# Start of a decoder-layer kernel: table and x in one transfer, squares on the GpSimd engine, and a plainer order of the first weight chunks

## Chip, cores, metric

The kernel runs on all 8 cores of one Trainium2 chip. Each core computes 64 of the 512 tokens and reads all the weights. There is no exchange between cores. The metric is the device time in microseconds of the slowest core.

## What is computed

One decoder layer in float32. This case concerns only its beginning, the first half-step FFN:

```python
h = rms_norm(x, ffn1_norm)                                  # x: 512 tokens x 1024
x = x + 0.5 * (silu(h @ w_gate) * (h @ w_up)) @ w_down      # w_gate, w_up: 1024 x 2816
# rms_norm(x, g) = x * rsqrt(mean(x * x) + 1e-6) * g
```

Behind it follow an input projection, causal mean pooling, sliding-window attention over 128 tokens, an output projection, a second such FFN, and a gated per-layer embedding.

## The kernel before

**Tokens and weights.** A core works on 192 tokens (64 of its own and the 128 in front of them, `TOK`). x lies transposed in SBUF, `x_t[128, 8, 192]`: 128 channels on the partitions, 8 tiles k of channels, 192 tokens. The weights come as one stream of chunks of 128 x 1024 float32 (512 KB), in the order of their use, through the queue of SyncE (SP), which issues them in a fixed order and waits for `w_used` once its ring of 34 slots (and some more) is full. In the first FFN a chunk is one tile of 128 hidden units of gate or up: 8 stationary blocks of 128 x 128.

**Split operands.** Each weight chunk and each tile of x is split in two numbers of the type float32r: `hi` is the value rounded, `lo` is the rest. ScalarE (ACT) makes `hi` of a chunk (L400) and of x times the gain (L415). VectorE (DVE) makes `lo` of a chunk, raw minus `hi` (L584), and of x (`h_lo`, L590). Per block k TensorE (PE) does a hi matmul (L790: `hi` of the weights against hi and lo of x, 384 columns) and a lo matmul (L792: `lo` of the weights against hi of x, 192 columns), both adding up in one PSUM bank. `gate_up_pass(c, part)` does this for a whole chunk: part 0 is the hi matmuls alone, part 1 the lo ones alone, no part does both block by block.

**The start.** SP issues the table of gains and sinks (L354), the first half of x (L355), the first half of chunk 0 (L356), the second half of x (L357), the second half of chunk 0 (L358), and then the other chunks (L350). ACT rounds tiles 0 to 3 of x, the first half of chunk 0 (L418), tiles 4 to 7 of x, then chunk 1, squares half of x (L423), chunk 2, squares the other half, chunks 3 and 4. DVE makes `h_lo` of the 8 tiles, and between them rounds the second half of chunk 0 (L597). Then it makes `lo` of chunks 0 to 2, adds up the squares in three steps (L602 to L604, 768, 384 and 192 elements a partition), and makes `lo` of chunks 3 and 4. PE begins with 17 small matmuls on `ones` (`keep_warm`, L804; each is two instructions in the trace), then does chunk 0 hi with one such filler between its blocks, chunk 1 hi, chunks 0 and 1 lo, chunk 2 hi, chunk 2 lo, the sum of squares over the partitions (L832), and from chunk 3 on whole chunks. The root mean square (`rstd1`) is only needed for what comes out of PSUM, on DVE (L616). GpSimd (POOL) does three memsets at the start, and nothing more until three additions (L380) at the end of the first FFN.

From chunk 3 on each pair of chunks goes through ACT (L431), DVE (L611, L616), ACT (L438), DVE (L620), ACT (L441) and DVE (L623), and ACT and DVE split the chunks ahead in between.

Of the kernel before, what the change touches and what calls it, by code (L numbers as in the profile page):

```python
# [44 lines left out]
WARM_UP = 17  # L45
# [75 lines left out]
TABLE = SINK + QP  # L121

# [12 lines left out]
def layer(nc, weights, x_in, table_in, consts_in, out):  # L135
    es = ExitStack()
    with es:
# [7 lines left out]
        table = sb("table", [P, TABLE])  # L145
# [38 lines left out]
        x_t = at("x_t", [P, KD, TOK], x_at)  # L184
# [54 lines left out]
        x_loaded = [sem(f"x_loaded{i}") for i in range(2)]  # L239
        table_loaded, consts_loaded = sem("table_loaded"), sem("consts_loaded")  # L240
# [3 lines left out]
        first_loaded, first_hi = sem("first_loaded"), sem("first_hi")  # L244
# [98 lines left out]
        def _(sp):  # L343
# [8 lines left out]
            first_chunk = weights[0:P * CHUNK].rearrange("(p n) -> p n", p=P)  # L352

            sp.dma_start(table[:], table_in).then_inc(table_loaded, 16)  # L354
            sp.dma_start(x_t[:, 0:HALF, :], x_in[:, 0:HALF, :]).then_inc(x_loaded[0], 16)  # L355
            sp.dma_start(raw[0][:, 0:COLS], first_chunk[:, 0:COLS]).then_inc(first_loaded, 16)  # L356
            sp.dma_start(x_t[:, HALF:KD, :], x_in[:, HALF:KD, :]).then_inc(x_loaded[1], 16)  # L357
            sp.dma_start(raw[0][:, COLS:], first_chunk[:, COLS:]).then_inc(raw_loaded[0], 16)  # L358
            for c, n, when in LOADS[1:]:
                if c == RAW_SLOTS:  # L360
                    sp.dma_start(consts[:], consts_in).then_inc(consts_loaded, 16)
                load(c, n, when)
# [21 lines left out]
        def _(act):  # L384
# [26 lines left out]
            act.wait_ge(table_loaded, 16)  # L411
            for part in range(2):
                act.wait_ge(x_loaded[part], 16)
                for k in range(part * HALF, (part + 1) * HALF):
                    nc.scalar.activation(h[:, k, 0, :], x_t[:, k, :], ACT.Copy, scale=gain(GAIN1 + k)).then_inc(h1_hi, 1)  # L415
                if part == 0:
                    act.wait_ge(first_loaded, 16)
                    nc.scalar.activation(hi[0][:, 0:COLS], raw[0][:, 0:COLS], ACT.Copy).then_inc(first_hi, 1)  # L418
            rounded[0] = 1
            for part in range(2):  # L420
                round_to(2 + part)
                cols = slice(part * HALF, (part + 1) * HALF)
                nc.scalar.activation(x_sq[:, cols, :], x_t[:, cols, :], ACT.Square).then_inc(x_squared, 1)  # L423
# [146 lines left out]
        def _(dve):  # L570
# [9 lines left out]
            def lo_to(n):  # L580

                for c in range(split[0], min(n, C_MIX)):
                    dve.wait_ge(*((w_hi_act, c) if c else (first_hi, 2)))
# [192 lines left out]
        def _(pe):  # L776
# [447 lines left out]
```

## Time and profile before

| | us |
|---|---|
| median of 3 runs | 275.05 (274.39 to 275.06) |
| time of the profiled execution | 275.15 |
| its span, slowest core (core 6) | 273.3 |
| spans of the other seven cores | 269.7 to 271.1 |
| PE busy in that span | 265.2 (97%) |
| DVE busy | 143.7 (53%) |
| ACT busy | 127.5 (47%) |
| POOL busy | 2.9 (1%) |

The time of an execution is 1.85 us more than the span of its slowest core. All times of instructions below are from the start of the span of their core. Matmuls are pipelined, so that busy times of neighbours overlap; what a matmul costs is read from the starts. The granted clock is given as a share of full speed: 1.00 is 2.4 GHz, 0.50 is 1.2 GHz.

### The profile page before, as it was taken

What the parts mean: (1) busy time and instruction counts of PE and PEld (TensorE: products, weight loads), DVE (VectorE), ACT (ScalarE), POOL (GpSimd) and SP (SyncE); (2) the same over time, 40 slices, a digit from 0 to 9 for tenths busy, and PEclk for the clock granted to TensorE, in tenths of its full rate; (3) what the DMA queues carried; (4) which work ended last, traced back from release to release, by engine and by line L of the source; (5) the groups of instructions that cost most, each with busy time, mean ns of one, the idle gap of its engine ahead of it and who ended that gap; (6) DMA issues with size and microseconds to landing.
All of it is one profiled execution on the core that took longest, in us unless ns stands there. A gap on an engine that the chain in (4) does not pass through costs nothing.

```text
span 273.3 us, 4439 instructions; the slowest of 8 cores (269.7 to 273.3 us)
## 1 busy us (share of the span) xinstructions
PE 265.2 (97%) x1819; PEld 218.2 (80%) x1819; DVE 143.7 (53%) x240; ACT 127.5 (47%) x224; POOL 2.9 (1%) x11
## 2 busy tenths in 40 slices
PE   8799999999999999999999999999999999999992
PEld 8799999999999999999999995657533334766672
DVE  0798999989898989885555435362420101000012
ACT  1796777676766667684444133553212110300031
POOL 0000000000000000000000020000000000000000
PEclk9999999999999999999999999999999999999999
DMA  5999999999999999999999999999999999999701
GB/s 97 368 323 354 338 344 349 343 340 343 300 328 336 339 332 345 345 340 344 339 342 348 334 319 345 324 330 327 352 341 345 345 342 334 337 333 329 258 2 38
DMA packets 15187, 85.93 MB, mean 314 GB/s; under 512 B 1856, under 2 KB 2240, under 8 KB 7104
## 3 DMA queue, kind: packets, MB, share of 16 engines
q1 hardware_dynamic: 15168, 85.66, 93.0%
q8 instruction: 14, 0.23, 0.4%
q14 instruction: 5, 0.04, 0.0%
HBM read 85.39 MB, written 0.26 MB: 313 GB/s over the span
## 4 chain that ended last, share of the span: by engine, by line
PE 88%; DVE 4%; DMA 3%; ACT 2%; SPq 1%; issue 0%; DVEq 0%
PE bank L790 35%; PE bank L863 33%; PE bank L792 16%; DMA twice<-in_weights 3%; DVE lo L584 2%; PE bank L797 2%; ACT hi L400 1%; PE bank L965 1%; PE bank L941 0%; DVE gate_up L611 0%; DVE gate_up L616 0%; PE bank L984 0%; PE bank L979 0%; PE bank L974 0%; DVE x_sq L602 0%
## 5 line engine op out<-in xcount | busy, mean ns | idle before, releaser
L790 PE MATMUL bank<-h,hi 128*128 128x384 f32 x352 | 101.7, 365 | 1.5 <-ACT hi L418 1.2
L584 DVE TENSOR_TENSOR lo<-twice,hi 128x1024 fp32r<-128x1024 f32 x66 | 80.1, 1222 | 15.7 <-ACT hi L400 15.4
L792 PE MATMUL bank<-h,lo 128*128 128x192 f32 x352 | 85.5, 253 | 0.0
L400 ACT ACTIVATE hi<-twice 128x1024 fp32r<-128x1024 f32 x65 | 68.0, 1051 | 17.3 <-PE bank L792 16.4
L790 PEld LDWEIGHTS bank<-h,hi 128*128 128x128 f32 x352 | 65.8, 188 | 2.1 <-ACT hi L418 1.4
L792 PEld LDWEIGHTS bank<-h,lo 128*128 128x128 f32 x352 | 65.6, 191 | 0.0
L863 PE MATMUL bank<-twice,h_f 128*64 128x512 f32 (+5 forms) x278 | 53.1, 475 | 0.0
L790 PE MATMUL bank<-act,hi 128*128 128x384 f32 x176 | 51.1, 364 | 0.0
L792 PE MATMUL bank<-act,lo 128*128 128x192 f32 x176 | 44.3, 252 | 0.0
L863 PEld LDWEIGHTS bank<-twice,h_f 128*64 128x64 f32 (+1 forms) x278 | 24.5, 143 | 20.7 <-issue 18.2
L792 PEld LDWEIGHTS bank<-act,lo 128*128 128x128 f32 x176 | 33.6, 191 | 0.0
L790 PEld LDWEIGHTS bank<-act,hi 128*128 128x128 f32 x176 | 33.0, 188 | 0.0
L759 DVE SCALAR_TENSOR_TENSOR act_nat<-bank,stat,gate_s 128x512 f32<-128x512 f32 (+1 forms) x3 | 2.1, 707 | 33.7 <-PE bank L863 33.7
L431 ACT ACTIVATE part_lo<-bank 128x384 f32<-128x384 f32 x22 | 10.7, 486 | 15.2 <-PE bank L792 15.2
L611 DVE TENSOR_TENSOR gate_up<-bank,part_lo 128x384 f32<-128x384 f32 x22 | 12.2, 556 | 7.0 <-ACT part_lo L431 7.0
L863 PE MATMUL bank<-twice,act 128*64 128x256 f32 x128 | 14.9, 380 | 0.0
L616 DVE TENSOR_TENSOR gate_up<-gate_up,rstd 128x384 f32<-128x384 f32 x22 | 12.3, 559 | 3.1
L863 PE MATMUL bank<-raw,h_f 128*64 128x512 f32 (+3 forms) x90 | 13.9, 433 | 0.0
L438 ACT ACTIVATE silu<-gate_up 128x192 f32<-128x192 f32 x22 | 8.0, 364 | 10.5 <-DVE gate_up L616 10.5
L863 PEld LDWEIGHTS bank<-twice,act 128*64 128x64 f32 x128 | 9.1, 137 | 4.7 <-issue 0.2
L554 ACT ACTIVATE gate_s<-bank,stat 128x512 f32<-128x512 f32 (+1 forms) x3 | 2.0, 651 | 21.2 <-PE bank L863 21.2
L804 PE MATMUL bank<-ones 128*128 128x128 f32 x48 | 9.7, 364 | 1.4 <-POOL stat L374 1.1
(139 smaller groups left out, 163.0 us busy)
## 6 DMA issues: line engine op xcount, KB each, us to landing
twice<-in_weights SPq DMA_DIRECT2D x63, 1024.0 KB, 23.1
raw<-in_weights SPq DMA_DIRECT2D x22, 512.0 KB, 15.0
twice<-in_weights SPq DMA_DIRECT2D x11, 512.0 KB, 13.1
x_t<-in_x SPq DMA_DIRECT2D x2, 384.0 KB, 6.8
consts<-in_consts SPq DMA_DIRECT2D x1, 672.0 KB, 36.1
twice<-in_weights SPq DMA_DIRECT2D x2, 256.0 KB, 7.2
out<-x_nat SPq DMA_DIRECT2D x2, 64.0 KB, 2.0
out<-x_nat SPq DMA_DIRECT2D x4, 32.0 KB, 1.9
```

Source lines behind the costliest of these rows:

```text
L400: nc.scalar.activation(hi_slot(c)[:], raw[SLOT[c]], ACT.Copy).then_inc(w_hi_act, 1)
L431: nc.scalar.activation(part_lo[:], psum[:, 2 * b:2 * b + 2, TOK:2 * TOK], ACT.Copy).then_inc(gu_copied, 1)
L438: nc.scalar.activation(silu[:], gate_up[:, 0, :], ACT.Silu).then_inc(silu_done, 1)
L584: nc.vector.tensor_tensor(lo[SLOT[c]][:], raw[SLOT[c]], f32(hi_slot(c)[:]), ALU.subtract)\
L611: link(nc.vector.tensor_tensor(gate_up[:], psum[:, 2 * b:2 * b + 2, 0:TOK], part_lo[:], ALU.add))
L616: nc.vector.tensor_tensor(gate_up[:], gate_up[:], rstd1[:].unsqueeze(1).broadcast_to([P, 2, TOK]), ALU.mult).then_inc(gu_scaled, 1)
L790: ins = nc.tensor.matmul(dst[:, 0:2 * TOK], w[0], x.rearrange("p a t -> p (a t)"), start=first, stop=False)
L792: ins = nc.tensor.matmul(dst[:, 0:TOK], w[1], x[:, 0, :], start=False, stop=last)
L797: return nc.tensor.transpose(dst, src, ident[rows, rows])
L804: nc.tensor.matmul(bank[7][:, 0:P], ones[:], ones[:], start=True, stop=True)
L863: return nc.tensor.matmul(dst, x, raw[SLOT[c]][:, col:col + n], start=first, stop=last)
L965: ins = nc.tensor.matmul(pv[rows, :], v_f[0:keys, n, rows], p[:, two, rows], start=n == 0, stop=n == 1)
```

## The change

Six edits, all of them in the first 20 us of the kernel:

- The table lies in front of x in one buffer, `table_x`, with rows of 56 + 8 x 192 = 1592 words (6368 bytes), and one DMA brings both. Chunk 0 comes whole, behind it, as any other chunk. SP issues two DMAs where it issued five.
- ACT waits for the whole of x, rounds its 8 tiles, then waits for chunk 0 and rounds its first half. Its two squares are gone.
- DVE makes `h_lo` of all 8 tiles, then rounds the second half of chunk 0 (on a semaphore of its own, `last_hi`), then makes `lo` of chunks 0 to 4. Its three additions are gone.
- POOL waits for x, squares it in two instructions of 768 elements a partition, and adds the squares up in three, of 768, 384 and 192.
- PE does chunks 0, 1 and 2 each as hi pass and then lo pass, one chunk after the other, without fillers in chunk 0.
- `WARM_UP` is 20 and not 17.

```diff
-WARM_UP = 17
+WARM_UP = 20
...
+TABLE_ROOM = 56
...
-        table = sb("table", [P, TABLE])
...
+        table_at = region(TABLE_ROOM)
         x_at, h_at = region(KD * TOK), region(2 * KD * TOK)
+        table_x = at("table_x", [P, TABLE_ROOM + KD * TOK], table_at)
+        table, x_t = table_x[:, 0:TABLE], table_x[:, TABLE_ROOM:].rearrange("p (k t) -> p k t", k=KD)
...
-            sp.dma_start(table[:], table_in).then_inc(table_loaded, 16)
-            sp.dma_start(x_t[:, 0:HALF, :], x_in[:, 0:HALF, :]).then_inc(x_loaded[0], 16)
-            sp.dma_start(raw[0][:, 0:COLS], first_chunk[:, 0:COLS]).then_inc(first_loaded, 16)
-            sp.dma_start(x_t[:, HALF:KD, :], x_in[:, HALF:KD, :]).then_inc(x_loaded[1], 16)
-            sp.dma_start(raw[0][:, COLS:], first_chunk[:, COLS:]).then_inc(raw_loaded[0], 16)
-            for c, n, when in LOADS[1:]:
+            sp.dma_start(table_x[:], x_in).then_inc(x_loaded, 16)
+            for c, n, when in LOADS:
...
+            def sum_squares(dst, a, b):
+
+                return nc.gpsimd.tensor_tensor(dst, a, b, ALU.add)
+
+            pool.wait_ge(x_loaded, 16)
+            for part in range(2):
+                cols = slice(part * HALF, (part + 1) * HALF)
+                nc.gpsimd.tensor_tensor(x_sq[:, cols, :], x_t[:, cols, :], x_t[:, cols, :], ALU.mult).then_inc(x_squared, 1)
+            pool.wait_ge(x_squared, 2)
+            sum_squares(x_sq[:, 0:4, :], x_sq[:, 0:4, :], x_sq[:, 4:8, :]).then_inc(x_squared, 1)
+            pool.wait_ge(x_squared, 3)
+            sum_squares(x_sq[:, 0:2, :], x_sq[:, 0:2, :], x_sq[:, 2:4, :]).then_inc(x_squared, 1)
+            pool.wait_ge(x_squared, 4)
+            sum_squares(sq_sum[:], x_sq[:, 0, :], x_sq[:, 1, :]).then_inc(sq_summed, 1)
...
-            act.wait_ge(table_loaded, 16)
-            for part in range(2):
-                act.wait_ge(x_loaded[part], 16)
-                for k in range(part * HALF, (part + 1) * HALF):
-                    nc.scalar.activation(h[:, k, 0, :], x_t[:, k, :], ACT.Copy, scale=gain(GAIN1 + k)).then_inc(h1_hi, 1)
-                if part == 0:
-                    act.wait_ge(first_loaded, 16)
-                    nc.scalar.activation(hi[0][:, 0:COLS], raw[0][:, 0:COLS], ACT.Copy).then_inc(first_hi, 1)
+            act.wait_ge(x_loaded, 16)
+            for k in range(KD):
+                nc.scalar.activation(h[:, k, 0, :], x_t[:, k, :], ACT.Copy, scale=gain(GAIN1 + k)).then_inc(h1_hi, 1)
+            act.wait_ge(raw_loaded[0], 16)
+            nc.scalar.activation(hi[0][:, 0:COLS], raw[0][:, 0:COLS], ACT.Copy).then_inc(first_hi, 1)
             rounded[0] = 1
-            for part in range(2):
-                round_to(2 + part)
-                cols = slice(part * HALF, (part + 1) * HALF)
-                nc.scalar.activation(x_sq[:, cols, :], x_t[:, cols, :], ACT.Square).then_inc(x_squared, 1)
             round_to(5)
...
             for k in range(KD):
-                if k == HALF + 1:
-                    dve.wait_ge(first_hi, 1)
-                    dve.wait_ge(raw_loaded[0], 16)
-                    nc.vector.tensor_copy(hi[0][:, COLS:], raw[0][:, COLS:]).then_inc(first_hi, 1)
                 dve.wait_ge(h1_hi, k + 1)
                 h_lo(k, GAIN1).then_inc(h1_ready, 1)
-            lo_to(3)
-            dve.wait_ge(x_squared, 2)
-            link(nc.vector.tensor_tensor(x_sq[:, 0:4, :], x_sq[:, 0:4, :], x_sq[:, 4:8, :], ALU.add))
-            link(nc.vector.tensor_tensor(x_sq[:, 0:2, :], x_sq[:, 0:2, :], x_sq[:, 2:4, :], ALU.add))
-            nc.vector.tensor_tensor(sq_sum[:], x_sq[:, 0, :], x_sq[:, 1, :], ALU.add).then_inc(sq_summed, 1)
+            dve.wait_ge(raw_loaded[0], 16)
+            nc.vector.tensor_copy(hi[0][:, COLS:], raw[0][:, COLS:]).then_inc(last_hi, 1)
             lo_to(5)
...
                     if c == 0 and part == 0:
-                        pe.wait_ge(first_hi, k // HALF + 1)
+                        if k % HALF == 0:
+                            pe.wait_ge((first_hi, last_hi)[k // HALF], 1)
                         pe.wait_ge(h1_ready, k + 1)
-                        if k:
-                            keep_warm(1)
...
-            gate_up_pass(0, 0)
-            pe.wait_ge(w_hi_act, 1)
-            gate_up_pass(1, 0)
-            for c in range(2):
+            for c in range(HI_FIRST):
+                if c:
+                    pe.wait_ge(w_hi_act, c)
+                gate_up_pass(c, 0)
                 wait_chunk(c)
                 gate_up_pass(c, 1)
-            pe.wait_ge(w_hi_act, 2)
-            gate_up_pass(2, 0)
-            wait_chunk(2)
-            gate_up_pass(2, 1)
             pe.wait_ge(sq_summed, 1)
```

## Rows read from the trace of the kernel before

**Rows 1.** The page: head, and the chain that ended last, by engine.
```profile
span 273.3 us, 4439 instructions; the slowest of 8 cores (269.7 to 273.3 us)
...
PE 88%; DVE 4%; DMA 3%; ACT 2%; SPq 1%; issue 0%; DVEq 0%
```

**Rows 2.** The list of cores: span and mean granted clock of core 0.
```profile
core 0: 270.7 us, clock 0.997
```

**Rows 3.** L611, once a pair of chunks, on core 0 and core 6: ns min/median/max, first and last start.
```profile
L611 DVE TENSOR_TENSOR gate_up<-bank,part_lo x22: 548/557/558, 19.8 to 113.6; 128x384 f32<-128x384 f32 x22
...
L611 DVE TENSOR_TENSOR gate_up<-bank,part_lo x22: 548/557/558, 19.8 to 115.2; 128x384 f32<-128x384 f32 x22
```

**Rows 4.** Timeline of core 6 to chunk 6: start, us, engine, instruction, count, [idle before, releaser].
```profile
0.74 0.39 SPq L354 DMA_DIRECT2D table<-in_table  x1
...
1.18 0.42 SPq L355 DMA_DIRECT2D x_t<-in_x  x1
...
7.24 1.49 ACT L415 ACTIVATE h<-x_t,table 128x192 fp32r<-128x192 f32 x4 [5.22 <-DMA x_t<-in_x]
7.73 1.45 DVE L590 SCALAR_TENSOR_TENSOR h<-x_t,table,h 128x192 fp32r<-128x192 f32 x4 [7.73 <-ACT h L415]
8.63 0.61 ACT L418 ACTIVATE hi<-twice 128x512 fp32r<-128x512 f32 x1
...
9.30 0.44 PE L790 MATMUL bank<-h,hi 128*128 128x384 f32 x1 [1.22 <-ACT hi L418]
...
9.72 0.42 PE L790 MATMUL bank<-h,hi 128*128 128x384 f32 x1
...
9.85 1.49 ACT L415 ACTIVATE h<-x_t,table 128x192 fp32r<-128x192 f32 x4 [0.60 <-DMA x_t<-in_x]
...
10.71 0.43 DVE L597 CAST hi<-twice 128x512 fp32r<-128x512 f32 x1
...
12.04 3.69 DVE L584 TENSOR_TENSOR lo<-twice,hi 128x1024 fp32r<-128x1024 f32 x3
...
16.12 1.59 PE L790 MATMUL bank<-h,hi 128*128 128x384 f32 x8
...
17.54 1.03 PE L792 MATMUL bank<-h,lo 128*128 128x192 f32 x8
...
18.41 0.51 PE L832 MATMUL bank<-sq_sum,ones 128*128 128x192 f32 x2
...
18.77 0.44 PE L790 MATMUL bank<-h,hi 128*128 128x384 f32 x1
...
25.73 0.25 PE L792 MATMUL bank<-h,lo 128*128 128x192 f32 x1
...
26.30 0.42 PE L790 MATMUL bank<-h,hi 128*128 128x384 f32 x1 [0.32 <-DVE lo L584]
```

**Rows 5.** The same timeline: the warm-up on PE, and the first of DVE's three additions.
```profile
1.11 6.96 PE L804 MATMUL bank<-ones 128*128 128x128 f32 x34 [1.11 <-POOL stat L374]
...
15.65 0.95 DVE L602 TENSOR_TENSOR x_sq<-x_sq 128x768 f32<-128x768 f32 x1
```

**Rows 6.** Core 6, 6 to 8 us: busy us by engine, clock, DMA share, GB/s.
```profile
6.00:8.00 2.00, 2.00 (x13) 1.88 (x12) 0.27 (x1) 0.76 (x3) 0.00 (x0) 1.00 0.95 299
```

**Rows 7.** Two cores whose PE idled: core 2 (timeline and two stretches), then core 7.
```profile
9.53 0.44 PE L790 MATMUL bank<-h,hi 128*128 128x384 f32 x1 [1.81 <-ACT hi L418]
...
10.00:12.00 2.00, 2.00 (x10) 2.00 (x10) 1.62 (x5) 1.62 (x5) 0.00 (x0) 0.50 1.01 374
12.00:14.00 2.00, 2.00 (x13) 2.00 (x11) 2.00 (x3) 2.00 (x3) 0.00 (x0) 0.67 1.04 350
...
9.97 0.44 PE L790 MATMUL bank<-h,hi 128*128 128x384 f32 x1 [2.95 <-ACT hi L418]
```

**Rows 8.** POOL's additions on core 6, one instruction's ns and the group's place, and DVE beside.
```profile
L380 POOL TENSOR_TENSOR sq_sum<-sq_sum,x_sq x3: 595/598/604, 161.6 to 163.1; 128x192 f32<-128x192 f32 x3
...
161.74 0.36 DVE L634 SCALAR_TENSOR_TENSOR x_t<-bank,x_t 128x192 f32<-128x192 f32 x1
```

More of the change, by code:

```diff
@@ L132, with layer @@
 HALO, LATER, OWNS = slice(0, P), slice(OWN, OWN + P), slice(P, TOK)
-def layer(nc, weights, x_in, table_in, consts_in, out):
+def layer(nc, weights, x_in, consts_in, out):
     es = ExitStack()
@@ L182, in layer @@
         hi = [at(f"hi{i}", [P, CHUNK], hi_at + 4 * CHUNK * i, F32R) for i in range(HI_SLOTS)]
-        x_t = at("x_t", [P, KD, TOK], x_at)
         h = at("h", [P, KD, 2, TOK], h_at, F32R)
@@ L238, in layer @@
         raw_loaded = [sem(f"raw_loaded{i}") for i in range(len(ring))]
-        x_loaded = [sem(f"x_loaded{i}") for i in range(2)]
-        table_loaded, consts_loaded = sem("table_loaded"), sem("consts_loaded")
+        x_loaded = sem("x_loaded")
+        consts_loaded = sem("consts_loaded")
         memsets, mask_rounded = sem("memsets"), sem("mask_rounded")
@@ L243, in layer @@
         h1_hi, h1_ready = sem("h1_hi"), sem("h1_ready")
-        first_loaded, first_hi = sem("first_loaded"), sem("first_hi")
+        first_hi, last_hi = sem("first_hi"), sem("last_hi")
         x_squared, sq_summed, stat1_done, rstd1_ready = (
@@ L350, in load @@
                 sp.dma_start(dst, src).then_inc(raw_loaded[SIGNAL[c]], 16)
-            first_chunk = weights[0:P * CHUNK].rearrange("(p n) -> p n", p=P)
-            sp.dma_start(table[:], table_in).then_inc(table_loaded, 16)
-            sp.dma_start(x_t[:, 0:HALF, :], x_in[:, 0:HALF, :]).then_inc(x_loaded[0], 16)
-            sp.dma_start(raw[0][:, 0:COLS], first_chunk[:, 0:COLS]).then_inc(first_loaded, 16)
-            sp.dma_start(x_t[:, HALF:KD, :], x_in[:, HALF:KD, :]).then_inc(x_loaded[1], 16)
-            sp.dma_start(raw[0][:, COLS:], first_chunk[:, COLS:]).then_inc(raw_loaded[0], 16)
-            for c, n, when in LOADS[1:]:
+            sp.dma_start(table_x[:], x_in).then_inc(x_loaded, 16)
+            for c, n, when in LOADS:
                 if c == RAW_SLOTS:
@@ L582, in lo_to @@
                 for c in range(split[0], min(n, C_MIX)):
-                    dve.wait_ge(*((w_hi_act, c) if c else (first_hi, 2)))
+                    if c:
+                        dve.wait_ge(w_hi_act, c)
+                    else:
+                        dve.wait_ge(first_hi, 1)
+                        dve.wait_ge(last_hi, 1)
                     nc.vector.tensor_tensor(lo[SLOT[c]][:], raw[SLOT[c]], f32(hi_slot(c)[:]), ALU.subtract)\
@@ L819, in gate_up_pass @@
                     ins.then_inc(w_used, 1)
-            gate_up_pass(0, 0)
-            pe.wait_ge(w_hi_act, 1)
-            gate_up_pass(1, 0)
-            for c in range(2):
+            for c in range(HI_FIRST):
+                if c:
+                    pe.wait_ge(w_hi_act, c)
+                gate_up_pass(c, 0)
                 wait_chunk(c)
                 gate_up_pass(c, 1)
-            pe.wait_ge(w_hi_act, 2)
-            gate_up_pass(2, 0)
-            wait_chunk(2)
-            gate_up_pass(2, 1)
             pe.wait_ge(sq_summed, 1)
@@ L1194 @@
     weights = weight_stream(a)
+    table = small_table(a)
     eye = np.eye(P, dtype=np.float32)
@@ L1197 @@
         "in_weights": weights,
-        "in_table": small_table(a),
     }
@@ L1208 @@
             **shared,
-            "in_x": np.ascontiguousarray(local.reshape(TOK, KD, P).transpose(2, 1, 0)),
+            "in_x": np.concatenate([table, np.zeros((P, TABLE_ROOM - TABLE), np.float32),
+                                    local.reshape(TOK, KD, P).transpose(2, 1, 0).reshape(P, -1)], 1),
             "in_consts": np.concatenate([
@@ L1217, in dram @@
         return nc.dram_tensor(name, v.shape, F32, kind="ExternalInput").ap()
-    ins = [dram(n) for n in ("in_weights", "in_x", "in_table", "in_consts")]
+    ins = [dram(n) for n in ("in_weights", "in_x", "in_consts")]
     out = nc.dram_tensor("out", [OWN, D], F32, kind="ExternalOutput").ap()
```

## The prediction, made before the changed kernel was run

> **What bounds the kernel now.** I read the head of the page and the chain that ended last first [rows 1]: 88% of the chain is PE, 4% DVE, 3% DMA. From chunk 6 on PE never waits long enough to be listed, so a change in the first 20 us moves the end by exactly as much as it moves the moment from which PE runs without a stop. The timeline of the slowest core, 6, gives that moment [rows 4]: after the first hi matmul at 9.30 PE works through chunks 0 to 5, and then sits 0.32 us for DVE's `lo` of chunk 6, which begins at 26.30. That 26.30 is the mark against which I compare; what lies behind it is not touched. The profiled execution took 275.15 us, 273.3 of them the span of core 6 and 1.85 around it, and is 0.1 us above the median of the runs (275.05). I work from 275.15.
>
> The list of cores shows something a reader should not pass over: core 6 takes 273.3 us [rows 1] and core 0 270.7, at a granted clock of 0.997 [rows 2]. Both start their first L611 at 19.8, but the last of the 22 comes at 115.2 on core 6 and at 113.6 on core 0 [rows 3]: core 6 is 1.7% slower pair by pair all through the first FFN. So the metric is the time of a core in this slow pace. The trace shows no cause. I assume that one core keeps it after the change.
>
> **The moment when x is there, X.** Now ACT starts on the first half of x at 7.24 and on the second at 9.85 [rows 4]. After the change nothing starts before the whole block of 128 x 6368 = 815 kB has landed. Two ways to its time on core 6: by 9.85 the queue had brought table, x and the first half of chunk 0, 1074 kB; the new block is 259 kB less, which at 299 GB/s [rows 6] is 0.87 us, and it is issued at 0.74, where the table was, while x's first issue is at 1.18, 0.44 us later [rows 4]: 9.85 - 0.87 - 0.44 = 8.5. Or from 7.24, by when 419 kB had come: 396 kB more are 1.3 us, less 0.44: 8.1. I take 8.2. Bounds: 9.0 if stragglers hold one DMA of this size longer, 6.9 if rows twice as long take the early trickle better.
>
> **From X to PE's start.** ACT rounds 8 tiles at 0.35 each (8.63 - 7.24 over 4 tiles [rows 4]): 2.8 us. Chunk 0 is 524 kB behind the block, 1.8 us at 299 GB/s, so it is there. Then L418, 0.61, and PE follows 0.06 later: X + 3.5 = 11.7, against 9.30 now. Fewer issues on SP bring every later chunk some 1.3 us earlier; nobody waits for them, so this is worth nothing.
>
> **PE from there.** A hi pass takes 1.42 us (16.12 to 17.54), a lo pass 0.87, the sum over the partitions 0.36 [rows 4]. DVE begins 0.49 behind ACT, does 8 `h_lo` by X + 3.4, the cast of 0.43 by X + 3.9, `lo` of chunk 0 (1.22) by X + 5.1. PE ends chunk 0 hi at X + 4.9, waits 0.2, and then goes lo, hi, lo, hi, lo: 3 x 0.87 + 2 x 1.42 = 5.45, to X + 10.6. DVE's later `lo`, at 1.22 each, are done at X + 6.4, 7.6 and 8.8, and ACT's roundings at X + 4.5 and 5.5, all ahead of need. With 0.36 for the sum chunk 3 starts at X + 11.0 = 19.2. It starts at 18.77 now. The late start of 2.4 us is nearly all won back: PE drops 7 fillers (two blocks with one between them start 0.42 apart, 9.30 and 9.72, and without it 0.18, so 0.24 each and 1.7 us in all), and no pass waits any more.
>
> Chunks 3 to 5 take 7.05 us (18.77 to 25.82, with the last lo matmul at 25.73 [rows 4]). DVE without its three additions (the first alone is 0.95 us [rows 5]) and ACT without two squares are ahead of PE, so the wait of 0.32, and the gap before it, fall away: chunk 6 starts at X + 18.0 = 26.2. Against 26.30 that is -0.1.
>
> **POOL.** The trace has no POOL operation of this width. An addition of 192 elements takes 0.598 us, and three with waits between them start 0.75 apart (161.6 to 163.1), so a wait costs 0.15 [rows 8]. Four times as wide I take four times as long, 2.39: three of 768, one of 384 (1.20) and one of 192 make 8.97, and with three waits 9.4, so `sq_summed` comes at X + 9.5. PE asks for it at X + 10.6. The cost is nothing, with 1.1 us of cover; a POOL 12% dearer would stall PE for the rest. Below, the fixed part of an instruction may make it cheaper; that changes nothing. By the Trainium skill (GPSIMD Engine Reference, Performance versus the Vector engine) 2048 elements take 4497 ns, which would make it an estimated 7 us in all; the sum stays the same.
>
> **The clock.** The warm-up of 17 ends at 8.07 (1.11 + 6.96 [rows 5]); three more at the full clock, 0.24 each, end it at 8.8. PE then idles until 11.7, 2.9 us. What such a gap does is shown by two cores [rows 7]: core 2 idled 1.81 us and then had the granted clock at 0.50 from 10 to 12 us and at 0.67 from 12 to 14, some 3.3 us at 1.2 GHz, in which half of PE's work is lost, 1.7 us. Core 7 idled 2.95 and kept 2.4 GHz. Now the gap is 1.22 on core 6 [rows 4], and it will be near 3 us on every core, so I expect the fall on most. It lies partly in the gap, so I take 1.5 us. Bounds are 0 (as core 7) and 3 (it stays low twice as long as on core 2). PE is the only engine that is late there, so all of it reaches the end.
>
> **Sum.** -0.1 + 1.5 = +1.4, so 275.15 + 1.4 = 276.5.
>
> **Rivals.**
> *POOL and DVE get in each other's way.* All of POOL's 9.4 us lie beside DVE operations that read two SBUF tiles (`h_lo`, `lo`). The only row with both at work has DVE at its usual 0.36 beside a POOL addition [rows 8], but that DVE operation reads PSUM and one SBUF tile, so it says little about this. If one of the two can only run when the other doesn't, POOL is first (it waits only for x) and DVE gets one operation in between two of POOL's. Three of 768 and the two short ones let four `h_lo` through by X + 10.7, the rest and the cast end at X + 12.5, `lo` of chunk 0 at X + 13.7, and chunk 3 starts 5.8 later, at X + 19.5: 8.5 us later, 285. With a better interleave, both engines' 9.4 and 8.1 us (8 x 0.36 + 0.43 + 4 x 1.22) one after the other still end at X + 17.5 and not X + 11: 6.5 us, 283; if POOL's wide instructions are cheaper than four narrow ones by a quarter, 281. I price it at 283. It decides as soon as DVE loses more than 2 us by X + 8. The Trainium skill (SBUF — State Buffer, Who interferes with whom) states this: "A DVE instruction with at most one SBUF input" does not contend, one with two contends with a GpSimd instruction that reads SBUF, and the port pair is held for a whole instruction. By that rule the time is this rival's; no run here has yet shown it.
>
> *The clock does not fall, or x comes early.* The gap can be shared out as on core 7, or X is 6.9 (the gap then 1.6). Then +1.4 becomes -0.1 to -1.4: 275.05 to 273.8. For it speaks core 7; against it that core 2 lost the clock after a gap of only 1.81 [rows 7].
>
> *No core is in the slow pace (the other side).* If, after the new start, all eight take core 0's pace, the slowest core ends 2.6 us earlier: 276.5 - 2.6 = 273.9, faster. It decides when not one core has it. Against it: all three timed runs lie near the profiled time, so a slow core seems always to be there.
>
> **Chances.** Forecast (275.5 to 277.9, from X and the clock) 0.42; POOL against DVE 0.36; clock kept or x early 0.14; no slow core 0.08. A measurement tells 0.3%, 0.8 us. Of the forecast's case four fifths lie above 275.9. Slower: 0.34 + 0.36 = 0.70. Same: 0.08 + 0.09 + 0.01 = 0.18. Faster: 0.12. The range over the cases goes from 274.2 to 284.5; the forecast's own is 275.5 to 277.9.
>
> **What would show it.** X: start of the first ACT rounding of x, 8.2 on the slowest core. PE's first hi matmul at X + 3.5 behind an idle gap of 2.9 us, and a granted clock of 0.50 behind it on most cores. POOL's five instructions 2.4, 2.4, 2.4, 1.2 and 0.6 us, L832 not waiting for them. DVE's `h_lo` 0.36 apart and `lo` at 1.22, as before; if they are longer, or DVE sits idle with its inputs ready while POOL works, the rival is true and I am wrong. Chunk 6 begins without a wait for DVE.

## The result and the profile after

The kernel after takes 277.83 us (median of 5 runs, the undisturbed ones 276.69 to 277.93), the kernel before 275.05 in the same job (5 runs, 274.39 to 275.23). The ratio is 1.0102, 95% interval 1.0066 to 1.0137: 1.0% slower. One execution of after, at 322.41 us, was disturbed: the ratio and its interval leave it out, as they do with such executions of the other kernels, while the median counts all five (277.59 without it). The profiled execution took 277.34 us, its slowest core, 6, has a span of 275.6.

The head of the page and the chain that ended last, against [rows 1]:

```profile
PE 264.0 (96%) x1811; PEld 216.7 (79%) x1811; DVE 146.6 (53%) x237; ACT 126.2 (46%) x222; POOL 9.3 (3%) x16
...
PE 92%; DVE 3%; DMA 2%; ACT 1%; issue 0%
PE bank L791 38%; PE bank L859 32%; PE bank L793 17%; DVE h L598 3%; DMA table_x<-in_x 2%; PE bank L798 2%; PE bank L961 1%; PE bank L937 0%; PE bank L980 0%; PE bank L975 0%; PE bank L970 0%; PE bank L896 0%; PE bank L1021 0%; ACT h L424 0
```

Two things stand out. DVE's busy time is up by 2.9 us, from 143.7, though its three additions are gone. And L598, the eight small `h_lo`, is 3% of the chain that sets the end, some 8 us: it has become the way to PE's start. The timeline of core 6 shows it, against [rows 4] (start, duration, then in brackets the idle time before and what ended it):

```profile
0.74 0.39 SPq L354 DMA_DIRECT2D table_x<-in_x  x1
...
7.06 2.87 ACT L424 ACTIVATE h<-table_x 128x192 fp32r<-128x192 f32 x8 [5.04 <-DMA table_x<-in_x]
7.11 3.01 POOL L379 TENSOR_TENSOR x_sq<-table_x 128x768 f32<-128x768 f32 x2 [6.04 <-DMA table_x<-in_x]
7.55 7.40 DVE L598 SCALAR_TENSOR_TENSOR h<-table_x,h 128x192 fp32r<-128x192 f32 x8 [7.55 <-ACT h L424]
...
10.19 2.89 POOL L374 TENSOR_TENSOR x_sq<-x_sq 128x768 f32<-128x768 f32 x2
...
10.50 0.61 PE L791 MATMUL bank<-h,hi 128*128 128x384 f32 x2 [1.87 <-ACT hi L426]
...
12.27 0.44 PE L791 MATMUL bank<-h,hi 128*128 128x384 f32 x1 [1.16 <-DVE h L598]
13.16 0.59 POOL L374 TENSOR_TENSOR sq_sum<-x_sq 128x192 f32<-128x192 f32 x1
...
13.35 0.44 PE L791 MATMUL bank<-h,hi 128*128 128x384 f32 x1 [0.63 <-DVE h L598]
...
14.87 0.42 DVE L605 CAST hi<-twice 128x512 fp32r<-128x512 f32 x1
...
15.35 1.65 PE L791 MATMUL bank<-h,hi 128*128 128x384 f32 x4 [1.56 <-DVE hi L605]
...
18.50 2.57 PE L791 MATMUL bank<-h,hi 128*128 128x384 f32 x8
...
24.27 0.47 PE L791 MATMUL bank<-h,hi 128*128 128x384 f32 x1
...
31.22 0.36 PE L791 MATMUL bank<-h,hi 128*128 128x384 f32 x1
```

X, ACT's first rounding, is at 7.06. ACT is done on time, at 9.93, and PE starts at 10.50. But DVE needs 7.40 us for eight `h_lo`. PE waits for them twice (1.16 and 0.63 us), and then 1.56 us for the cast of chunk 0's second half, which stands behind them on DVE. Chunk 3 begins at 24.27 (18.77 before) and chunk 6 at 31.22, without a wait (26.30 before).

Taken in narrow windows the same trace shows how DVE and POOL alternate. First three rows of DVE's L598, each from a window of its own, then those of POOL:

```profile
7.55 1.24 DVE L598 SCALAR_TENSOR_TENSOR h<-table_x,h 128x192 fp32r<-128x192 f32 x1 [7.55 <-ACT h L424]
...
8.71 3.51 DVE L598 SCALAR_TENSOR_TENSOR h<-table_x,h 128x192 fp32r<-128x192 f32 x2
...
12.14 2.15 DVE L598 SCALAR_TENSOR_TENSOR h<-table_x,h 128x192 fp32r<-128x192 f32 x3
...
7.11 1.47 POOL L379 TENSOR_TENSOR x_sq<-table_x 128x768 f32<-128x768 f32 x1 [6.04 <-DMA table_x<-in_x]
...
8.53 1.58 POOL L379 TENSOR_TENSOR x_sq<-table_x 128x768 f32<-128x768 f32 x1
...
10.19 1.81 POOL L374 TENSOR_TENSOR x_sq<-x_sq 128x768 f32<-128x768 f32 x1
...
12.08 1.00 POOL L374 TENSOR_TENSOR x_sq<-x_sq 128x384 f32<-128x384 f32 x1
```

POOL's five instructions end at 8.57, 10.11, 12.00, 13.08 and 13.75. The first five `h_lo` end at 8.78, 10.32, 12.22, 13.29 and 13.96, each 0.21 us after one of them, and they take 0.74 to 1.97 us each. The last three, with POOL at rest, are at the usual 0.41. So DVE gets one operation through for each of POOL's.

The granted clock of core 6 in stretches of 2 us (PE busy, then the clock as a share of full speed, DMA):

```profile
12.00:14.00 2.00, 0.88 (x2) 0.96 1.02 315
14.00:16.00 2.00, 0.66 (x2) 0.50 0.98 326
16.00:18.00 2.00, 2.00 (x10) 0.50 0.91 305
18.00:20.00 2.00, 2.00 (x9) 0.50 1.03 342
20.00:22.00 2.00, 2.00 (x15) 0.84 1.04 319
```

The clock is at 1.2 GHz from 13.83 to 20.66, 6.8 us. All eight cores have such a stretch of 6.8 us, beginning between 10.9 and 13.8, behind PE's idle gap and its waits for `h_lo`.

The cores, against [rows 1, 2]:

```profile
core 0: 274.9 us, clock 0.984
...
core 6: 275.6 us, clock 0.983
core 7: 273.4 us, clock 0.988
```

The eight lie between 273.4 and 275.6, and none stands apart any more. From chunk 6 to the end of its span core 6 took 273.3 - 26.3 = 247.0 us before and takes 275.6 - 31.2 = 244.4 now, the figure that core 0 had before (270.7 - 26.35, its first hi matmul of chunk 6):

```profile
26.35 0.41 PE L790 MATMUL bank<-h,hi 128*128 128x384 f32 x1 [0.46 <-DVE lo L584]
```

Read from the starts of the hi matmuls of whole chunks, a hi and a lo matmul together come every 0.2844 us on all eight cores; before, core 6 had 0.2900 and the others 0.2844. I call these the quick and the slow pace. So chunk 6 came 4.9 us later and the end only 2.3.

### The profile page after: what moved, and what is told of

Same layout as the page of the kernel before. It is cut to its first block, busy times and chain, and to the rows that moved or that the text cites. A ratio compares the mean times of both kernels' runs of the same rounds, so it can differ in the third digit from the quotient of the medians.

```text
span 275.5 us, 4413 instructions; the slowest of 8 cores (273.4 to 275.6 us)
## 1 busy us (share of the span) xinstructions
PE 263.8 (96%) x1811; PEld 216.4 (79%) x1811; DVE 146.6 (53%) x237; ACT 126.1 (46%) x222; POOL 9.3 (3%) x16
## 4 chain that ended last, share of the span: by engine, by line
PE 92%; DVE 3%; DMA 2%; ACT 1%; issue 0%
PE bank L791 38%; PE bank L859 32%; PE bank L793 17%; DVE h L598 3%; DMA table_x<-in_x 2%; PE bank L798 2%; PE bank L961 1%; PE bank L937 0%; PE bank L980 0%; PE bank L975 0%; PE bank L970 0%; PE bank L896 0%; PE bank L1021 0%; ACT h L424 0%; ACT open_s L570 0%
## 5 line engine op out<-in xcount | busy, mean ns | idle before, releaser
L592 DVE TENSOR_TENSOR lo<-twice,hi 128x1024 fp32r<-128x1024 f32 x66 | 80.0, 1222 | 15.2 <-ACT hi L411 15.1
L791 PEld LDWEIGHTS bank<-h,hi 128*128 128x128 f32 x352 | 67.1, 192 | 6.5 <-ACT hi L426 2.4
L793 PEld LDWEIGHTS bank<-h,lo 128*128 128x128 f32 x352 | 66.5, 194 | 0.2 <-DVE lo L592 0.2
L791 PE MATMUL bank<-act,hi 128*128 128x384 f32 x176 | 50.1, 359 | 0.0
L859 PEld LDWEIGHTS bank<-twice,h_f 128*64 128x64 f32 (+1 forms) x278 | 24.4, 143 | 20.8 <-issue 18.2
L598 DVE SCALAR_TENSOR_TENSOR h<-table_x,h 128x192 fp32r<-128x192 f32 x8 | 7.4, 993 | 7.8 <-ACT h L424 7.8
```

The source lines that it names most:

```text
L592: nc.vector.tensor_tensor(lo[SLOT[c]][:], raw[SLOT[c]], f32(hi_slot(c)[:]), ALU.subtract)\
L598: return nc.vector.scalar_tensor_tensor(h[:, k, 1, :], x_t[:, k, :], gain(first + k), f32(h[:, k, 0, :]), ALU.mult, ALU.subtract)
L791: ins = nc.tensor.matmul(dst[:, 0:2 * TOK], w[0], x.rearrange("p a t -> p (a t)"), start=first, stop=False)
L793: ins = nc.tensor.matmul(dst[:, 0:TOK], w[1], x[:, 0, :], start=False, stop=last)
L859: return nc.tensor.matmul(dst, x, raw[SLOT[c]][:, col:col + n], start=first, stop=last)
```

## The experiments

All were run for time against the kernel before (medians 274.76 to 274.94 us in the four jobs). Every one of them computes the whole layer. "Chunk 3" and "chunk 6" are the starts of their first hi matmul.

### POOL alone, and the change without POOL

*e1_squares_back*, the kernel after with the squares taken off POOL:

```diff
-            pool.wait_ge(x_loaded, 16)
-            ... (the two squares and the three additions on POOL)
+                round_to(2 + part)
+                nc.scalar.activation(x_sq[:, cols, :], x_t[:, cols, :], ACT.Square).then_inc(x_squared, 1)
...
+            lo_to(3)
+            ... (the three additions on DVE, as before)
```

> The changed kernel, with the squares of x back on ACT and their additions back on DVE, as in the kernel before; POOL does memsets only. Theory (DVE and POOL block each other): DVE's eight h_lo take 2.9 us again and not 7.4, and PE's first chunk is through 4 us earlier, so that chunk 3 starts near 18 to 19.5 us on the slowest core and not at 24.3; the time is near 274, 3 to 4 us under the changed kernel. Rival (the late start and the clock alone cost it, POOL is harmless): the h_lo go back to 2.9 us without the end moving by more than 1 us, near 277.

Measured: 273.16 us, ratio to before 0.9949 (0.9927 to 0.9971). It is faster than both kernels. Its slowest core, 3:

```profile
5.92 2.88 ACT L409 ACTIVATE h<-table_x 128x192 fp32r<-128x192 f32 x8 [3.91 <-DMA table_x<-in_x]
6.41 2.84 DVE L587 SCALAR_TENSOR_TENSOR h<-table_x,h 128x192 fp32r<-128x192 f32 x8 [6.41 <-ACT h L409]
...
9.16 0.42 DVE L594 CAST hi<-twice 128x512 fp32r<-128x512 f32 x1
...
9.37 1.68 PE L785 MATMUL bank<-h,hi 128*128 128x384 f32 x8 [0.71 <-ACT hi L411]
```

The eight `h_lo` take 2.84 us with the same load, the same order and the same operands, and PE never waits for them. Chunk 3 comes at 16.9 on this core and chunk 6 at 24.4. So POOL's five instructions, with all that follows from them, cost 277.83 - 273.16 = 4.7 us, and the rest of the change saves 1.4 (0.0051 of 275). The two medians come from different jobs; by the two ratios to before (1.0102 and 0.9949) the cost is 4.2. The same holds for the differences below: with intervals of 0.2 to 0.4% on each ratio, the first decimal of each is uncertain.

The clock tells something too. PE idles 0.6 to 2.9 us ahead of its start here, as in after, but the granted clock falls on one core only (core 1, for 3.4 us), where in after it fell on all eight.

*e2_pool_alone*, the kernel before with only the squares moved:

```diff
-                nc.scalar.activation(x_sq[:, cols, :], x_t[:, cols, :], ACT.Square).then_inc(x_squared, 1)
...
+            for part in range(2):
+                pool.wait_ge(x_loaded[part], 16)
+                nc.gpsimd.tensor_tensor(x_sq[:, cols, :], x_t[:, cols, :], x_t[:, cols, :], ALU.mult).then_inc(x_squared, 1)
+            ... (the three additions on POOL)
```

> The kernel before with only the squares and their additions moved to POOL, its three loads at the start, order of chunks and fillers kept. Theory (blocking): each of POOL's five instructions holds up one DVE operation of two SBUF tiles; the last h_lo moves from 12.1 to about 15 us, chunk 3 from 18.8 to about 22, and the time goes up 3 us, to 278. Rival (POOL is harmless, DVE is relieved of 1.9 us): 274.5 to 275.

Measured: 277.18 us, ratio 1.0098 (1.0069 to 1.0127). Core 2:

```profile
6.72 1.47 POOL L383 TENSOR_TENSOR x_sq<-x_t 128x768 f32<-128x768 f32 x1 [5.66 <-DMA x_t<-in_x]
7.23 2.16 DVE L601 SCALAR_TENSOR_TENSOR h<-x_t,table,h 128x192 fp32r<-128x192 f32 x4 [7.23 <-ACT h L430]
...
11.37 2.94 POOL L378 TENSOR_TENSOR x_sq<-x_sq 128x768 f32<-128x768 f32 x2
11.42 2.03 DVE L608 CAST hi<-twice 128x512 fp32r<-128x512 f32 x1
...
13.51 0.49 PE L810 MATMUL bank<-ones 128*128 128x128 f32 x2 [2.68 <-DVE hi L608]
```

POOL alone makes the kernel before as slow as the whole change does. It also shows that an operation on DVE that reads only one SBUF tile is held: the cast of 0.42 takes 2.03, beside a POOL addition, and PE waits 2.68 us for it.

*e7_pool_two*, after with POOL's two squares only, the additions on DVE as before:

```diff
-            pool.wait_ge(x_squared, 2)
-            sum_squares(x_sq[:, 0:4, :], x_sq[:, 0:4, :], x_sq[:, 4:8, :]).then_inc(x_squared, 1)
-            ... (and the other two additions on POOL)
+            ... (the three additions on DVE behind lo_to(3))
```

> The changed kernel with POOL's two squares kept and its three additions given back to DVE, behind the lo of chunk 2 as in the kernel before. Theory (one DVE instruction is held for each POOL instruction): two of the eight h_lo are long (1.2 to 1.6 us), six are 0.4; the eight take 4.9 us and not 7.4; chunk 1 starts 2.5 us earlier than in the changed kernel; the time is 274.5 to 275.5. Rival (the cost is in the first POOL instruction or in the additions alone): the eight take under 4 or over 6.5 us.

Measured: 275.38 us, ratio 1.0021 (1.0002 to 1.0041). Two instructions of POOL's, two held `h_lo`. Core 0:

```profile
7.42 3.01 POOL L375 TENSOR_TENSOR x_sq<-table_x 128x768 f32<-128x768 f32 x2 [6.36 <-DMA table_x<-in_x]
7.86 4.75 DVE L588 SCALAR_TENSOR_TENSOR h<-table_x,h 128x192 fp32r<-128x192 f32 x8 [7.86 <-ACT h L414]
```

Eight take 4.75 us, between 2.84 and 7.40. Of the 4.7 us the squares make 2.2 (275.38 - 273.16) and the additions 2.5; by the ratios it is 2.0 and 2.2.

*e6_pool_late*, after with POOL starting when all `h_lo` are made:

```diff
             pool.wait_ge(x_loaded, 16)
+            pool.wait_ge(h1_ready, KD)
```

> The changed kernel with POOL's squares started only when DVE has made all eight h_lo. Theory (any DVE instruction with two SBUF tiles waits for a POOL instruction that is under way): h_lo at 0.36 apart again, but the lo of chunks 0 to 3 take 2.5 to 3 us apiece and not 1.2, POOL's sum is there about 14 us after x or later, and L830 on PE waits for it; chunk 3 starts near 21 to 22 on the slowest core, the time is 275 to 276. Rival (only h_lo with its pointer to the gain is blocked, or the two share by turns of a few elements): lo stay at 1.22 us and chunk 3 starts near 19.

Measured: 275.94 us, ratio 1.0051 (1.0022 to 1.0079). Core 3:

```profile
6.27 2.84 DVE L599 SCALAR_TENSOR_TENSOR h<-table_x,h 128x192 fp32r<-128x192 f32 x8 [6.27 <-ACT h L425]
...
9.56 2.29 DVE L593 TENSOR_TENSOR lo<-twice,hi 128x1024 fp32r<-128x1024 f32 x1
...
10.73 2.44 POOL L380 TENSOR_TENSOR x_sq<-table_x 128x768 f32<-128x768 f32 x1
...
17.98 1.45 POOL L374 TENSOR_TENSOR sq_sum<-x_sq 128x192 f32<-128x192 f32 x1
...
19.49 0.59 PE L829 MATMUL bank<-sq_sum,ones 128*128 128x192 f32 x2 [1.25 <-POOL sq_sum L374]
```

The `h_lo` are quick again, and the wait has moved to `lo`: 2.29, 2.48, 2.86, 2.03 and 1.61 us for chunks 0 to 4 in place of 1.22. POOL is held as well: its square of 1.47 takes 2.44, its last addition of 0.59 takes 1.45. In these rows neither engine is served first; each goes on when the other's instruction has ended. And because POOL is late and held, PE also stands 1.25 us for POOL's own sum, which it did not do in after. Chunk 3 starts at 19.78, 14.0 us behind X, where e1 has 11.0 on its core 3.

### One load

*e3_one_load*, the kernel before with table and x in one transfer and chunk 0 whole, the order of work unchanged:

```diff
-            sp.dma_start(table[:], table_in).then_inc(table_loaded, 16)
-            ... (the two halves of x and of chunk 0)
+            sp.dma_start(table_x[:], x_in).then_inc(x_loaded, 16)
```

> The kernel before with only the loads changed: table and x in one DMA of 6368-byte rows, chunk 0 whole behind it; ACT, DVE and PE in the order of before. Theory (long rows bring x faster: all of x by 7.1 us on the slowest core and not by 9.9): ACT and DVE are through x 2 us earlier, PE's first matmul is near 9, chunk 3 starts near 17.5 to 18.5, and the time is 274 to 275. Rival (the block was early in the changed kernel only because fewer transfers compete, or the wait for chunk 0 whole eats it): no change from 275.05.

Measured: 274.48 us, ratio 0.9988 (0.9966 to 1.0010), no difference that can be told. Chunk 3 starts at 17.1 to 20.0 (17.9 to 19.9 before), and two cores are in the slow pace. What e1 wins over before is more than this load gives.

### The clock

*e4_fillers*, after with PE kept busy before all blocks of chunk 0:

```diff
-WARM_UP = 20
+WARM_UP = 28
...
+                        if k:
+                            keep_warm(4)
                         pe.wait_ge(h1_ready, k + 1)
```

> The changed kernel with PE kept busy through its waits: 28 small matmuls of warm-up and not 20, and 4 more before each block of chunk 0 but the first. POOL and DVE as in the changed kernel. Theory (POOL's blocking and the fall of the clock are two costs that add up): the granted clock stays at 1.00 from 7 us on, h_lo still take 7.4 us, chunk 3 starts near 22.5 and not at 24.3, and the time is 276, 2 us under the changed kernel. Rival (the clock costs nothing, since PE waits for DVE anyway): the time stays at 277.8.

Measured: 278.60 us, ratio 1.0148 (1.0120 to 1.0175). Expected was 276. The clock stays at 1.00, but four fillers and their block take 1.07 us, and before blocks 5 to 7 PE had not been waiting. The test is flawed and says nothing of what the clock costs. The next is better:

*e5_fillers_early*, fillers only where PE waits for a held `h_lo`:

```diff
-WARM_UP = 20
+WARM_UP = 28
...
+                        if 0 < k <= HALF:
+                            keep_warm(4)
```

> The changed kernel with 28 small matmuls of warm-up and not 20, and 4 more before blocks 1 to 4 of chunk 0 only, where PE waits for DVE (in the run before this one they also stood before blocks 5 to 7, where it does not wait). Theory (the clock is a cost of its own on top of POOL's blocking): clock at 1.00 throughout, h_lo as slow as in the changed kernel, chunk 1 starts near 16.5 and not at 18.5, chunk 3 near 22.5 and not at 24.3, time near 276. Rival: the time stays at 277.8 because DVE's lo, not PE, sets chunk 3.

Measured: 276.02 us, ratio 1.0060 (1.0035 to 1.0085). Core 6, its eight `h_lo` and the stretches that were at 0.50 in after:

```profile
6.56 7.42 DVE L598 SCALAR_TENSOR_TENSOR h<-table_x,h 128x192 fp32r<-128x192 f32 x8 [6.56 <-ACT h L424]
```

```profile
14.00:16.00 2.00, 0.80 (x7) 1.00 0.96 342
16.00:18.00 2.00, 2.00 (x17) 1.00 1.09 313
```

DVE is held exactly as in after, at the full clock. So the lowered clock is worth 277.83 - 276.02 = 1.8 us (1.2 by the ratios), and POOL's holding of DVE by itself 276.02 - 273.16 = 2.9. The traces agree: from X to chunk 3 it takes 15.6 to 15.7 us on all eight cores of e5 and 16.3 to 17.6 on those of after, 0.7 to 1.9 us more. One flaw is left in e5: before block 4 PE waits for the cast and only then runs its four fillers, so that on core 6 the lo pass of chunk 0 starts at 16.07 where `lo` was ready at 15.65. The clock is worth up to 0.4 us more than these differences say.

### The pace

Before, 18 of 22 undisturbed executions in one job had a core with a span of 272.7 or more, and 65 of 88 in all four jobs; the trace of after has no core in the slow pace. In the traces of before, e1 and e3 a lasting slow pace began at chunk 3 or chunk 6, on a core whose PE had just waited there for DVE's `lo`; in e6 it began at chunk 3, behind the wait for POOL's sum. Five more cores (1 and 5 of before, 0 of e3, 6 of e1, 5 of e6) were at 0.290 in chunks 3 to 5 and at 0.284 from chunk 6 on, behind a wait there. So the theory: the pace is drawn anew when PE restarts behind such a wait, and after is spared because POOL had made it so late that it never waits again. Five kernels tested it.

*e9_chunk6_ahead*, e1 with a longer warm-up and chunk 6 split one step earlier:

```diff
-WARM_UP = 20
+WARM_UP = 25
...
-                round_to(ahead(f) if f else 6)
+                round_to(ahead(f) if f else 7)
...
-                    lo_to(6)
+                    lo_to(7)
```

> The first experiment's kernel (squares on ACT and DVE) with a warm-up of 25 and not 20, and chunk 6 rounded and split one step earlier, before DVE waits for the root mean square. Theory (the slow pace of 0.290 us a block is drawn when PE starts again behind a wait for DVE's lo at chunk 6, and without that wait every core gets 0.2844): all eight cores have 0.2844, PE goes from chunk 3 to chunk 6 in 6.95 us, the slowest span is 269.5 to 270 us and the time 271.5, the lowest so far. Rival (the pace is a matter of the core or of chance and not of the wait): one or two cores in eight stay at 0.290 and the time is 273.

Measured: 273.94 us, ratio 0.9965 (0.9942 to 0.9989). The wait at chunk 6 is gone, but three cores are in the slow pace, from chunk 3 on, where PE had waited; core 3:

```profile
18.33 0.44 PE L785 MATMUL bank<-h,hi 128*128 128x384 f32 x1 [0.41 <-DVE lo L581]
```

A miss: removing one wait is not enough, and it gained nothing over e1.

*e10_hold_chunk3*, e9 with six fillers ahead of chunk 3, and *e13_chunk3_held_long*, with eighteen:

```diff
+            keep_warm(6)
             for c in range(HI_FIRST, C_DOWN1):
```

> The version with the squares back on ACT and DVE, WARM_UP 25 and chunk 6 split one step ahead, and in addition six warm-up matmuls (0.27 us each, 1.6 us) ahead of chunk 3, so that PE arrives there after DVE has made lo of chunk 3 and starts chunk 3 and 6 without a wait. The computation is unchanged. Theory (pace drawn at a restart behind a wait): no core at 0.2900 where before three of eight had it; the slow cores' 2.7 us fall away and at most 1.6 come in, less the wait of 0.1 to 1.6 that it replaces; slowest span 271.0 to 271.8, median about 273.2, against 273.9 without the hold. Rival (pace unrelated to waits): again some cores at 0.2900, their spans up to 1 us longer than without the hold, median 274.5 to 275.

> The version with the squares back on ACT and DVE, WARM_UP 25 and chunk 6 split one step ahead, with eighteen warm-up matmuls (0.27 us each, 4.8 us) ahead of chunk 3 instead of six or none: chunk 3 starts at 21.1 to 22.5. The computation is unchanged. Theory (0.2900 appears only where PE is close behind the other engines, which with six fillers it still was): no core at 0.2900, chunk 6 at 28 to 29.4, slowest span about 273.9, median 275.7. Rival (by chance in any execution whose clock is not lowered): a core or two in 0.2900 in most executions, median 277 to 278.

Measured: e10 273.91 us, ratio 0.9976 (0.9940 to 1.0013), where 273.2 was expected. One core, 0, was in the slow pace, from chunk 3 on:

```profile
17.11 0.36 DVE L599 TENSOR_TENSOR sq_sum<-x_sq 128x192 f32<-128x192 f32 x1
...
17.52 0.59 PE L822 MATMUL bank<-sq_sum,ones 128*128 128x192 f32 x2
```

Its `lo` of chunk 3 was ready 0.6 us before PE came to it. PE seems to have waited a little earlier, for the sum of squares: that ended at 17.47, and the two matmuls on it take 0.59 us, as on core 1, which did wait for it (0.44 us) and stayed quick; on a core that did not wait they take 0.51. e13 276.68 us, ratio 1.0079 (1.0043 to 1.0116), with no core in the slow pace and no wait; the median is a microsecond above the expected 275.7 because cores 1 and 5 had the clock at 0.50 for 3.4 us in chunks 0 and 1, and began chunk 3 at 23.3 where the others had 20.8 to 21.9.

*e11_dve_late_chunk6*, after with a wait put back at chunk 6:

```diff
+                if f == 1:
+                    dve.wait_ge(gu_scaled, f + 1)
+                    for _ in range(3):
+                        link(nc.vector.tensor_tensor(act_f[:], gate_up[:, 0, :], gate_up[:, 1, :], ALU.mult))
                 lo_to(ahead(f))
```

> The kernel after, with three needless additional multiplications of 384 into 192 elements on DVE behind its second L617, some 0.4 us each, so that lo of chunk 6 comes about 1.2 us later and PE, which now starts chunk 6 at 31.2 on the slowest core without waiting, waits some 0.5 to 0.8 us for it. The computation is unchanged. Theory (the pace of a hi block, 0.2844 or 0.2900 us, is drawn anew each time PE restarts behind a wait for DVE in chunks 3 to 6, and the kernel after is spared it only because it no longer waits there): some core, about one in five to eight of those that wait, shows 0.2900 to the end of the FFN, whose span is 2.7 us longer on top of the wait, so the median is 278.6 + up to 2.7, about 280.5. Rival (the pace belongs to something else in the new start, for instance to the order of the first chunks or to the late clock): all eight cores stay at 0.2844 and the median is 277.8 plus the wait, 278.3 to 278.6.

Measured: 278.44 us (278.01 to 278.67), ratio 1.0151 (1.0104 to 1.0199). The wait is there on all eight cores; core 2:

```profile
32.47 0.41 PE L795 MATMUL bank<-h,hi 128*128 128x384 f32 x1 [0.78 <-DVE lo L592]
```

But all eight stay at 0.2844, and no execution of six has a span above 276.9. The theory's number, 280.5, missed, and the rival's 278.3 to 278.6 came in: a wait at chunk 6 does not by itself bring the slow pace. But all eight cores also had their clock lowered before chunk 3, so the test did not isolate the wait.

*e12_start_held*, the kernel before with PE's start held:

```diff
-WARM_UP = 17
+WARM_UP = 33
```

> The kernel before with WARM_UP 33 in place of 17: sixteen more warm-up matmuls, 0.24 us each at the full clock, so that PE's first hi matmul comes about 12.0 on all cores (it was 7.8 to 10.0) and chunk 3 at about 21.5 (it was 17.9 to 19.9), with the clock kept, DVE and ACT well ahead and no wait at chunks 3 and 6. The computation is unchanged. Theory (a core falls into the pace of 0.2900 only where PE runs close behind DVE and ACT; kernels whose chunk 3 started after 21 us had it on no core): no core at 0.2900, chunk 6 at about 28.5, slowest span 28.5 + 244.4 + 0.1 = 273.0, median 274.8 to 275.0: PE's 2 us later start costs the slowest core nothing. Rival (0.2900 is drawn by chance on a core or two in any execution whose clock is not lowered): one core in eight at 0.2900 again, slowest span 275 to 276, median 276.5 to 277.5.

Measured: 273.84 us (272.99 to 275.54, 12 runs), ratio 0.9972 (0.9945 to 0.9999). The warm-up ends at 10.4 to 11.6 and PE starts 0.3 to 3.4 us later than before; core 0, which had started at 7.91:

```profile
2.77 8.78 PE L804 MATMUL bank<-ones 128*128 128x128 f32 x59
11.30 0.42 PE L790 MATMUL bank<-h,hi 128*128 128x384 f32 x1
...
20.00 0.47 PE L790 MATMUL bank<-h,hi 128*128 128x384 f32 x1
```

A start up to 3.4 us later is not slower, but 0.8 to 1.1 us faster (0.8 by the ratio, 1.1 by the medians); 274.8 to 275.0 was expected. PE was held for less than planned, chunk 3 at 18.9 to 20.0 and not at 21.5. In the trace no core waits at chunk 3 but core 7 (0.02 us), three wait at chunk 6 (0.1 to 0.6 us), none is in the slow pace, and of twelve executions three have a core with a span of 272.7 or more (273.4 to 273.7), against 13 of 17 of the kernel before in the same job.

What the runs carry, on the 8 cores of fourteen profiled executions of fourteen kernels:

| cores | number | in the slow pace for three chunks or longer |
|---|---|---|
| full clock before chunk 3; PE waited for the sum or for `lo` of chunk 3 or 6 | 36 | 14, of them 9 to the end |
| full clock before chunk 3; no such wait | 33 | 0 |
| clock lowered before chunk 3 (10 with such a wait) | 43 | 0 |

The short wait of core 0 of e10, read from the 0.59 us above, is counted. So the slow pace was seen only behind a wait, and the wait is not sufficient: 22 cores of the 36 stayed quick. It was also seen on no core whose clock had fallen. The kernel after has both, no wait and a lowered clock, on all eight cores; the second row, in which all cores of e4 and e5 are, shows that cores at the full clock escape it too when they do not wait. What draws the pace stays open.

## Why the prediction was right and wrong

The forecast was 276.5, its own range 275.5 to 277.9; 277.83 lies inside, 0.07 us from its edge. The direction was right. The mechanism was not: the forecast had POOL free of charge, and the first rival, priced at 283, is the one that happened. That the number held is luck: the loss that was left out was made up for by three other steps that came out on the other side. On core 6, step by step:

- **X.** Forecast 8.2, measured 7.06: 1.1 us better. On the eight cores it is 5.7 to 7.3. The stated lower bound was 6.9, "if rows twice as long take the early trickle better", and the time came out near it: both ways of working it out from the steady rate, 8.1 and 8.5, were too late.
- **PE's start at X + 3.5.** Measured 10.50, X + 3.4. The idle gap was 1.9 us and not 2.9.
- **POOL, the step that failed.** "The cost is nothing" rested on POOL's own finishing time. POOL was shorter than I took it, 6.6 us (7.11 to 13.75) and not 9.4, a wide instruction 1.5 to 1.8 us and not 2.39, and the sum of squares kept nobody waiting. The harm came through DVE. The cast of chunk 0 ended at X + 8.2 where X + 3.9 was forecast, and PE stood for it. Without the lower clock (below) chunk 3 would begin at 24.27 - 2.0 = 22.3, X + 15.2 against the forecast X + 11.0: 4.2 us. Without POOL the forecast for this stretch holds: e1 has X + 10.8 to X + 11.5 on its seven cores at the full clock. The timed comparison has 2.9 (e5 against e1): e1 gives part of its lead back by waits for DVE from chunk 3 to chunk 6 (7.4 to 9.1 us on seven cores, 6.9 in e5), and the pace is also different. The 7 us that the prediction gave beside its sum for POOL's five instructions were nearer to 6.6 than its own 9.4.
- **The clock.** I took 1.5 us, with 3 as the upper bound. It fell on all eight cores and for 6.8 us, twice as long as on core 2 before. On core 6 that costs 1.0 in chunk 0 (`lo` was ready at 16.63, so a lo pass of 0.87 could have ended at 17.5, and chunk 1 began at 18.50) and 1.0 from chunk 1 to chunk 3 (5.77 against 4.80 in e5 at the full clock): 2.0. By e5, timed, 1.8. The size was nearly right, on a premise that failed: I had it from the idle gap ahead of PE's start. That gap was 1.9 us and not 2.9, and e1, with gaps of 0.6 to 2.9 us, lost the clock on one core of eight. It fell on all eight cores in each kernel in which DVE was held during chunk 0 and PE had no group of fillers for its waits (after, e2, e7, e11).
- **Chunks 3 to 6.** 7.05 forecast, 6.95 measured, and chunk 6 begins without a wait, as said.
- **The slow pace.** "I assume that one core keeps it" failed: no core has it, worth 247.0 - 244.4 = 2.6 us. Nor was a slow core "always" there before, as the three runs had seemed to say: 23 of 88 later executions had no span of 272.7 or more. I had given this 0.08 on its own, and it came together with the POOL rival, which I had not priced.

The sum on core 6, starting from the forecast's +1.4: POOL +4.2, the clock +0.5 more, X -1.1, chunks 3 to 6 -0.1, the pace -2.6, which gives +2.3; the profiled executions differ by 2.2.

**The rival's price** of 283 was 5 us too high. It took POOL at 9.4 us and X at 8.2, and had a slow core as before. It was right in form: one DVE operation between two of POOL's, and four of the eight `h_lo` through when POOL ends, the fifth 0.21 us later. It decided "as soon as DVE loses more than 2 us by X + 8"; DVE lost 4.3. The Trainium skill (SBUF — State Buffer, Who interferes with whom) said that a DVE instruction with two SBUF inputs contends with a GpSimd instruction that reads SBUF, for the whole instruction; the trace agrees, with ends 0.21 us apart. I had set against it a row in which DVE reads PSUM and one SBUF tile [rows 8], and said myself that it tells little, and still gave "nothing" the larger chance. That the cast is held too agrees with the Trainium skill (GPSIMD Engine Reference, Key points), which names "DVE instructions in a 2-port perf mode" beside those with two SBUF inputs; in e2 it took 2.03 us for 0.42. In which mode the cast ran no run shows.

**Not foreseen at all** was that the rest of the change is good: without POOL it is 0.5% faster than before (e1). PE starts at 9.4 to 10.9, 0.1 to 1.6 us later than on the same core before, and is still at chunk 3 earlier on seven of eight cores (16.8 to 19.3, before 17.9 to 19.9), without seven fillers and without waits between passes. I had worked this out as -0.1 with X at 8.2; by X at 7.1 it is -1.2, and the timed ratio makes it -1.4.

## What to carry to other kernels

Work moved to GpSimd isn't free just because GpSimd has time: ask first whether VectorE works on SBUF at that moment. Here, beside each GpSimd operation, one short VectorE operation took as long as it, so that a few wide GpSimd instructions among many short VectorE operations, on the way to TensorE's start, cost the most (4.7 us). Starting GpSimd when VectorE's short operations were done (e6) still cost 2.8 us against e1, now in VectorE's long ones and in a wait for GpSimd's own result. And before one core's extra time is carried through a sum, ask what makes it and look at more than three runs: here the slow core came and went by chance, and with the change it was gone.

## What the runs showed of the hardware that was not expected

- VectorE and GpSimd hold each other both ways: `h_lo` of 0.41 us up to 1.97, `lo` of 1.22 up to 2.86, GpSimd's square of 1.47 up to 2.44.
- GpSimd's instructions in after, each with one held VectorE operation beside it: additions of 192 elements a partition 0.59 us, 384 1.00, 768 1.81; squares of 768 elements 1.47 to 1.58. Four times the width is three times the time.
- The matmul pairs of whole chunks run at 0.2844 or at 0.2900 us on an undisturbed core at the full clock. From chunk 6 on a core keeps one of the two for the 90 us that the first FFN still has of such chunks; over the whole kernel the slower one costs 2.6 us. The slower one was seen only behind a wait of PE, and on no core whose clock had fallen before.
- A start of PE up to 3.4 us later made the kernel before 0.3% faster (e12; the interval, 0.9945 to 0.9999, only just excludes no change).
- With rows of 6368 bytes table and x, 815 kB in one transfer, let ACT begin at 5.7 to 7.3 us on the eight cores, with the whole of x, on core 6 at 7.06; before, core 6 had its first half at 7.24 and its second at 9.85 [rows 4]. By itself (e3) this did not change the time.
